# Quarter-array rotary scores and an even split of the query latents in an eight-core attention and expert block

**Profiler page.** The page is one execution under the profiler, slowest core; times in us unless marked ns, Lnnn a source line. Parts: engine busy times, 40 slices in busy tenths (PEclk is TensorE's granted clock), DMA queues, the critical chain, the costliest instruction groups (busy, mean ns, idle before and its releaser), DMA issues.

```text
span 436.1 us, 5524 instructions; the slowest of 8 cores (431.1 to 436.1 us)
## 1 busy us (share of the span) xinstructions
PE 347.2 (80%) x2090; PEld 189.4 (43%) x2090; DVE 232.4 (53%) x522; ACT 126.9 (29%) x327; POOL 83.2 (19%) x89
## 2 busy tenths in 40 slices
PE   1899999999999999999856571927776767677764
PEld 1677676776455485765533321313222222222221
DVE  2656164232768881122467298997745354545453
ACT  4543263552659442101300331231211111111110
POOL 0296100000000000000037030531623232322000
PEclk9899999999999999999987575875955555555555
DMA  8999999585791997689419999999999999999993
GB/s 189 316 340 330 331 263 354 188 253 192 234 316 74 319 325 237 216 307 332 171 56 295 326 334 337 337 342 347 335 348 316 330 344 342 340 345 345 343 318 116
DMA packets 15535, 125.20 MB, mean 287 GB/s; under 512 B 1775, under 2 KB 2159, under 8 KB 3860
## 3 DMA queue, kind: packets, MB, share of 16 engines
q0 software_dynamic: 9504, 68.16, 46.5%
q1 hardware_dynamic: 5564, 55.40, 38.9%
q10 hardware_dynamic: 440, 1.27, 1.0%
HBM read 124.56 MB, written 0.27 MB: 286 GB/s over the span
## 4 chain that ended last, share of the span: by engine, by line
PE 52%; DMA 28%; DVE 9%; issue 6%; another core or an unknown queue 2%; ACT 1%; POOL 0%; SPq 0%; DVEq 0%; POOLq 0%; ACTq 0%
DMA stash<-in_experts,chosen 14%; PE wide_bank L457 13%; PE wide_bank L477 12%; DMA ring<-in_experts,chosen 11%; PE wide_bank L706 3%; DMA x_room<-in_xT 3%; PE wide_bank L854 3%; PE wide_bank L484 3%; PE wide_bank L492 2%; PE wide_bank L863 2%; PE wide_bank L532 2%; PE wide_bank L714 2%; DVE region_c L1493 1%; PE wide_bank L829 1%
## 5 line engine op out<-in xcount | busy, mean ns | idle before, releaser
L854 PE MATMUL wide_bank<-h_part,tail 64*128 64x512 f32 x256 | 67.6, 615 | 40.3 <-DVE region_b L1493 38.7
L854 PEld LDWEIGHTS wide_bank<-h_part,tail 64*128 64x128 f32 x256 | 29.4, 268 | 82.9 <-issue 77.9
L1147 ACT ACTIVATE region_b<-region_b 128x1 f32<-128x1 f32 x64 | 13.0, 203 | 143.9 <-DVE region_b L1493 141.7
L1493 DVE CUSTOM_DVE_ANT_0 region_c<-ring,wide_bank 128x1024 f32<-128x1024 f32 x30 | 36.6, 1220 | 30.5 <-DMA ring<-in_experts,chosen 28.6
L477 PE MATMUL wide_bank<-x_part,w_part 128*128 128x512 f32 x192 | 45.6, 394 | 0.0
L443 POOL DMA_INDIRECT squares<-in_experts,chosen x6 | 5.7, 954 | 197.7 <-DVE chosen L1456 176.3
L477 PEld LDWEIGHTS wide_bank<-x_part,w_part 128*128 128x128 f32 x192 | 35.5, 188 | 9.5 <-issue 1.5
L443 POOL DMA_INDIRECT ring<-in_experts,chosen x30 | 28.4, 948 | 46.5 <-PE wide_bank L863 43.4
L1159 DVE TENSOR_TENSOR w_part<-ring,w_part 128x1024 fp32r<-128x1024 f32 x10 | 12.9, 1293 | 36.6 <-ACT w_part L904 36.6
L863 PE MATMUL wide_bank<-ring,region_c 128*32 128x256 f32 x240 | 28.1, 555 | 0.0
L492 PE MATMUL wide_bank<-x_part,w_part 128*128 128x512 f32 x48 | 15.1, 483 | 11.0 <-ACT x_part L904 11.0
(11 more groups left out here) (285 smaller groups left out, 573.1 us busy)
## 6 DMA issues: line engine op xcount, KB each, us to landing
ring<-in_w SPq DMA_DIRECT2D x13, 2048.0 KB, 13.7
x_room<-in_w SPq DMA_DIRECT2D x3, 2048.0 KB, 14.6
late<-in_w SPq DMA_DIRECT2D x2, 2048.0 KB, 15.8
ring<-in_w SPq DMA_DIRECT2D x2, 1536.0 KB, 14.1
ring<-in_w SPq DMA_DIRECT2D x4, 512.0 KB, 11.4
ring<-in_xtok SPq DMA_DIRECT2D x1, 2048.0 KB, 9.8
region_a<-in_w SPq DMA_DIRECT2D x1, 2048.0 KB, 10.7
x_room<-in_xT SPq DMA_DIRECT2D x3, 512.0 KB, 12.5
```

What stands on the lines that cost most here:

```text
L854: last = mm(bank[2 * (i % 2) + g], selector[own, i % SELECTORS, :], h2_part[k][own, :], start=(k == 0), stop=(k == 1))
L1147: nc.scalar.activation(gelu[:, i:i + 1], dots[:, i:i + 1], ACT.Gelu).then_inc(gelued, 1)
L1493: v.tensor_tensor_reduce(product, expert_rows(i)[:, 0:D], wide_bank[i % 2][:], 1.0, 0.0, ALU.mult, ALU.add, dots[:, i:i + 1]).then_inc(dot ...
```

**Starting point.**

| what | value |
|---|---|
| median of 3 runs | 437.66 us (437.29 to 438.07) |
| profiled execution | 437.94 us; span of its slowest core 436.1 us |
| spans of the 8 cores | 431.1 to 436.1 us |
| mean granted TensorE clock of core 2, the slowest | 0.801 of full |
| TensorE (PE) busy | 347.2 us, 80% |
| VectorE (DVE) busy | 232.4 us, 53% |
| ScalarE (ACT) busy | 126.9 us, 29% |
| chain that ended last | PE 52%, DMA 28%, DVE 9%, issue 6% |

**Reference program.**

```python
cq = rms_norm(cq, mla_q_latent_norm[l])                   # 384 query latents of a token
qb = jnp.einsum('bsr,rc->bsc', cq, mla_w_uq[l]).reshape(b, s, MLA_HEADS, MLA_QK_DIM)   # 8 x (128 + 64)
q_nope, q_rope = qb[..., :MLA_NOPE_DIM], qb[..., MLA_NOPE_DIM:]
q_rope = apply_rope(q_rope, cos[:, None, :], sin[:, None, :])
...
k_rope = apply_rope(kr, cos, sin)                         # one rotated key of 64 for all heads
k_rope = jnp.broadcast_to(k_rope[:, :, None, :], (b, s, MLA_HEADS, MLA_ROPE_DIM))
qb = rms_norm(jnp.concatenate([q_nope, q_rope], axis=-1), mla_q_norm[l])
kb = rms_norm(jnp.concatenate([k_nope, k_rope], axis=-1), mla_k_norm[l])
yb = causal_attention(qb, kb, vb)                         # 512 tokens (axes swapped first)
...
x = x + peer(h2, peer_w_query[l], peer_sub_keys[l], peer_u[l], peer_v[l])
```

**Change tried.**

- **Scores.** The rotated queries of two head pairs lie one above the other in 128 partitions, and the rotated key is held twice, in partitions 0 to 63 and 64 to 127. A new function `mla_scores` makes the scores of two pairs of heads together: four unrotated products, then four rotated ones, each in another quarter (64 rows by 64 columns) of the array. It takes both banks, and is called once before the transposes of the key latents and once after.
- **Turning the rotated queries.** Two transposes of 128 columns replace four of 64.
- **Query latents.** The 384 columns of the latent product are divided into two halves of 192 where they were 256 and 128. ScalarE's two copies and two squares become one each; its three copies of transposed latents become four. The host reorders the rows and columns of the weight of the queries, and the gains, to match.
- VectorE squares the queries in two instructions instead of one.

```diff
-    cq, cqT = sb("cq", [P, 2 * P]), sb("cqT", [P, QC, OWN])
+    cq, cqT = sb("cq", [P, HALF_RANK]), sb("cqT", [P, QC, OWN])
...
-        kr_sq, kr_gained = early("kr_sq", [ROPE, T]), early("kr_gained", [ROPE, T])
-        q, qnT, qrT = early("q", [P, PAIRS, MLA_QK]), early("qnT", [P, PAIRS, P]), early("qrT", [ROPE, PAIRS, P])
+        kr_sq, kr_gained = early("kr_sq", [ROPE, T]), early("kr_gained", [P, T])
+        q, qnT, qrT = early("q", [P, 2, 2 * MLA_QK]), early("qnT", [P, PAIRS, P]), early("qrT", [P, PAIRS // 2, P])
...
-            def scores(a):
+            def da_scores(a):
                 dest = bank[a % 2]
                 if a >= 2:
                     pe.wait_ge(scaled, a - 1)
                 own = [slice(g * OWN, (g + 1) * OWN) for g in range(2)]
-                if a < DA_TILES:
-                    for g in range(2):
-                        last = mm(dest[own[g], :], qaT[:, a, own[g]], ka[:, 2 * a + g, :], start=True, stop=True)
-                else:
-                    j = a - DA_TILES
+                for g in range(2):
+                    last = mm(dest[own[g], :], qaT[:, a, own[g]], ka[:, 2 * a + g, :], start=True, stop=True)
+                last.then_inc(scored, 1)
+
+            def mla_scores(pair):
+
+                own = [slice(g * OWN, (g + 1) * OWN) for g in range(2)]
+                for j in range(2 * pair, 2 * pair + 2):
+                    a = DA_TILES + j
+                    pe.wait_ge(scaled, a - 1)
                     pe.wait_ge(k_out, square_no(K_NOPE + 2 * j + 1) + 1)
                     for g in range(2):
-                        mm(dest[own[g], :], qnT[:, j, own[g]], kn[:, 2 * j + g, :], start=True, stop=False)
-                    for g in range(2):
-                        last = mm(dest[own[g], :], qrT[:, j, own[g]], kr_gained[:], start=False, stop=True)
-                last.then_inc(scored, 1)
+                        mm(bank[a % 2][own[g], :], qnT[:, j, own[g]], kn[:, 2 * j + g, :], start=True, stop=False)
+                for g in range(2):
+                    for row in range(2):
+                        j, col = 2 * pair + row, (row + g) % 2
+                        rows = slice(row * ROPE, (row + 1) * ROPE)
+                        last = mm(bank[(DA_TILES + j) % 2][own[col], :], qrT[rows, pair, own[col]], kr_gained[rows, :],
+                                  start=False, stop=True)
+                        if g == 1:
+                            last.then_inc(scored, 1)
...
-                mm(bank[0][0:OWN, 0:2 * P], hoT[:, c, :], w[:, c, 0:2 * P], start=(c == 0), stop=(c == DC - 1))
-                last = mm(bank[0][OWN:P, 0:P], hoT[:, c, :], w[:, c, 2 * P:3 * P], start=(c == 0), stop=(c == DC - 1))
+                for g in range(2):
+                    last = mm(bank[0][g * OWN:(g + 1) * OWN, 0:HALF_RANK], hoT[:, c, :],
+                              w[:, c, g * HALF_RANK:(g + 1) * HALF_RANK], start=(c == 0), stop=(c == DC - 1))
             last.then_inc(cq_mm, 1)
...
-            pe.wait_ge(cq_sq, 2)
+            pe.wait_ge(cq_sq, 1)
             pe.wait_ge(tok_out, 1)
             mm(bank[1][:, 0:1], twin, small[:, 0:1], start=True, stop=True).then_inc(cq_pair, 1)
             key_product(K_CKV + 1)
             pe.wait_ge(cq_done, 1)
-            for b in range(2):
-                last = nc.tensor.transpose(bank[1][:, (b + 1) * P:(b + 2) * P], cq[:, b * P:(b + 1) * P], ident)
-            last.then_inc(cqT_mm, 1)
+            nc.tensor.transpose(bank[1][:, P:2 * P], cq[:, 0:P], ident)
+            nc.tensor.transpose(bank[1][0:OWN, 2 * P:3 * P], cq[:, P:HALF_RANK], ident).then_inc(cqT_mm, 1)
...
-            mm(bank[1][0:ROPE, :], twin[:, 0:ROPE], kr[:], start=True, stop=True).then_inc(kr_mm, 1)
+            mm(bank[1], twin, kr[:], start=True, stop=True).then_inc(kr_mm, 1)
...
-                        last = nc.tensor.transpose(bank[6][:, j * P:(j + 1) * P], q[:, j, 0:NOPE], ident)
+                        last = nc.tensor.transpose(bank[6][:, j * P:(j + 1) * P],
+                                                   q[:, j // 2, j % 2 * NOPE:(j % 2 + 1) * NOPE], ident)
                     last.then_inc(qT_mm, 1)
-                    for j in range(PAIRS):
-                        last = nc.tensor.transpose(bank[7][0:ROPE, j * P:(j + 1) * P], q[:, j, NOPE:MLA_QK], ident)
+                    for k in range(2):
+                        last = nc.tensor.transpose(bank[7][:, k * P:(k + 1) * P], q[:, k, 2 * NOPE:2 * MLA_QK], ident)
...
-            scores(DA_TILES)
-            scores(DA_TILES + 1)
+            mla_scores(0)
             turn_probs(2)
             turn_probs(3)
-            scores(DA_TILES + 2)
             pe.wait_ge(k_mean, CKV_TILE + 1 + PAIRS)
             for r in range(RC):
                 for b in range(TB):
@@ -689,7 +699,7 @@
                     last = nc.tensor.transpose(bank[4 + at // 4][:, (at % 4) * P:(at % 4 + 1) * P],
                                                ckv[:, r, b * P:(b + 1) * P], ident)
             last.then_inc(ct_mm, 1)
-            scores(DA_TILES + 3)
+            mla_scores(1)
...
-            copy(cq[0:OWN, :], bank[0][0:OWN, 0:2 * P]).then_inc(cq_out, 1)
-            copy(cq[OWN:P, 0:P], bank[0][OWN:P, 0:P]).then_inc(cq_out, 1)
-            nc.scalar.activation(q_tmp[0:OWN, 0:2 * P], bank[0][0:OWN, 0:2 * P], ACT.Square,
-                                 accum_out=small[0:OWN, 0:1]).then_inc(cq_sq, 1)
-            nc.scalar.activation(q_tmp[OWN:P, 0:P], bank[0][OWN:P, 0:P], ACT.Square,
-                                 accum_out=small[OWN:P, 0:1]).then_inc(cq_sq, 1)
+            copy(cq[:], bank[0][:, 0:HALF_RANK]).then_inc(cq_out, 1)
+            nc.scalar.activation(q_tmp[:, 0:HALF_RANK], bank[0][:, 0:HALF_RANK], ACT.Square, accum_out=small[:, 0:1]
+                                 ).then_inc(cq_sq, 1)
...
-            for c, (col, lat) in enumerate(((P, 0), (2 * P, 1), (P + OWN, 2))):
-                copy(cqT[:, c, :], bank[1][:, col:col + OWN], gain(G_QLAT + lat)).then_inc(cqT_out, 1)
+            for c in range(2):
+                copy(cqT[:, c, :], bank[1][:, P + c * OWN:P + (c + 1) * OWN], gain(G_QLAT + c)).then_inc(cqT_out, 1)
+            for g in range(2):
+                copy(cqT[g * OWN:(g + 1) * OWN, 2, :], bank[1][0:OWN, 2 * P + g * OWN:2 * P + (g + 1) * OWN],
+                     gain(G_QLAT + 2 + g, OWN)).then_inc(cqT_out, 1)
...
-                copy(q[:, 2 * s:2 * s + 2, :], bank[6 * (1 - s)][:, 0:384].rearrange("p (j n) -> p j n", j=2)
-                     ).then_inc(uq_out, 1)
+                copy(q[:, s, :], bank[6 * (1 - s)][:, 0:2 * MLA_QK]).then_inc(uq_out, 1)
...
-            copy(kr_gained[:], bank[1][0:ROPE, :], rope_gain[:]).then_inc(kr_done, 1)
+            copy(kr_gained[:], bank[1], rope_gain[:]).then_inc(kr_done, 1)
...
-                    copy(qrT[:].rearrange("p j n -> p (j n)"), bank[7][0:ROPE, :]).then_inc(qT_out, 1)
+                    copy(qrT[:].rearrange("p j n -> p (j n)"), bank[7][:, 0:2 * P]).then_inc(qT_out, 1)
...
-            first, second = q[:, :, NOPE:NOPE + ROPE // 2], q[:, :, NOPE + ROPE // 2:MLA_QK]
-            over = lambda table: table.unsqueeze(1).to_broadcast([P, PAIRS, ROPE // 2])
+            q_nope = q[:, :, 0:2 * NOPE].rearrange("p s (k n) -> p s k n", k=2)
+            q_rope = q[:, :, 2 * NOPE:2 * MLA_QK].rearrange("p s (k n) -> p s k n", k=2)
+            first, second = q_rope[:, :, :, 0:ROPE // 2], q_rope[:, :, :, ROPE // 2:ROPE]
+            over = lambda table: table.unsqueeze(1).unsqueeze(1).to_broadcast([P, 2, 2, ROPE // 2])
+            rotated = [turn[:, k].rearrange("p (s k) n -> p s k n", s=2) for k in range(4)]
             for k, (x, table) in enumerate(((first, cos_q), (second, sin_q), (first, sin_q), (second, cos_q))):
-                chain.add(v.tensor_tensor(turn[:, k], x, over(table), ALU.mult))
+                chain.add(v.tensor_tensor(rotated[k], x, over(table), ALU.mult))
             chain.sync()
-            chain.add(v.tensor_tensor(first, turn[:, 0], turn[:, 1], ALU.subtract))
-            chain(v.tensor_tensor(second, turn[:, 2], turn[:, 3], ALU.add))
+            chain.add(v.tensor_tensor(first, rotated[0], rotated[1], ALU.subtract))
+            chain(v.tensor_tensor(second, rotated[2], rotated[3], ALU.add))
             view = q_tmp[:].rearrange("p (j n) -> p j n", j=PAIRS)
-            v.tensor_tensor(view, q[:], q[:], ALU.mult).then_inc(q_turned, 1)
+            squared = view.rearrange("p (s k) n -> p s k n", s=2)
+            chain.add(v.tensor_tensor(squared[:, :, :, 0:NOPE], q_nope, q_nope, ALU.mult))
+            v.tensor_tensor(squared[:, :, :, NOPE:MLA_QK], q_rope, q_rope, ALU.mult).then_inc(q_turned, 1)
+            chain.sync()
...
-    uq = slots(a["mla_w_uq"][0], 2, 2)
+    uq_cols = np.arange(MLA_HEADS * MLA_QK).reshape(MLA_HEADS // 2, 2, MLA_QK)
+    uq_cols = np.concatenate([uq_cols[:, :, :NOPE].reshape(MLA_HEADS // 2, -1),
```

(45 more changed lines are left out.)

**Effect.** About level: a run takes 0.4% less time than it did.

The changed kernel takes 436.31 us (median of 8 runs) against 437.75 us of the kernel before beside it; the ratio of the two is 0.996, with a 95% interval of 0.9945 to 0.9975, or 1.1 to 2.4 us less. Disturbed executions, in which two to four cores ran 10 to 38 us longer at a lower clock, are left out of every ratio and mean span here.

The account below looks back on a forecast made before the run. TensorE was taken to bound the kernel from query latents to attention's end; 2.2 us (rotated scores), 0.9 (latents) and 0.2 (transposes) make 3.3, less a 0.8 us bank wait, 2.5 us net: 435.2 us, range 434.0 to 436.8 us.

Parts of the forecast that it names:

- latents: 192 in place of 256 columns a half: Query latent product on TensorE: 2.75 us with 192 columns a half against 3.67 us with 256, saving 0.9 us.
- two transposes in place of four: Transposes of the rotated queries on TensorE: two of four at 0.11 us each saved, 0.2 us.
- rotated products in quarters (2.0), and fewer changes of the array's split (0.15): Rotated scores on TensorE: two groups replace four, 2.0 us; one or two fewer split changes, 0.15 us; taken as 2.2 us.
- the new wait for the bank: Before the fourth score tile: TensorE wants the bank at 146.2 us, VectorE frees it about 147.0; about 0.8 us given back.
- at the first token product: Net gain after the attention scores: TensorE's 3.3 us less the 0.8 us wait, 2.5 us, moving the gather phase forward.
- the weights land ahead of their use, nothing else takes it: Behind the scores: weights arrive before they are needed, so nothing else should take the net gain of 2.5 us.
- The quarters run side by side: Rotated scores: row halves of the array overlap, as read from 64-row expert products at 0.26 us against unrotated 0.215 us.
- The strongest way to the other side: Scores: quarters run in turn, holding both banks delays VectorE by more than the latents' 1.1 us; 438.3 us, slower's chance 0.05.

**Why the prediction was right, and too hopeful.**

The prediction was 435.2 us, 2.5 us less than before, in a range of 434.0 to 436.8 us. The kernel took 436.31 us, by the ratio 1.75 us less than the kernel before (1.1 to 2.4 us by its interval). The main cause is plain: **TensorE, which worked without a gap from the query latents to the scores, does 3.2 us less there; it waits 1.03 us of that for VectorE to empty a PSUM bank, and the 2.16 us that are left bring forward the gathers of the expert rows, and with them the end of the cores.** Repeated beside the kernel before on a second chip, the changed kernel's mean span over the 8 cores was 431.94 us against 434.16 us, 2.22 us less. Of the 0.75 us by which the forecast was too hopeful, 0.34 us lie in the steps up to the first product with the token rows; the rest, between that point and the slowest core's time, is within the noise.

Step by step, with times measured on each core from the first transpose of the token factors (from there to the first product with the token rows it was 84.65 us before and 82.49 us after):

| step of the prediction | forecast, us | measured, us |
|---|---|---|
| latents: 192 in place of 256 columns a half | 0.9 | 0.85 |
| two transposes in place of four | 0.2 | 0.23 |
| rotated products in quarters (2.0), and fewer changes of the array's split (0.15) | 2.2 | 2.13 (1.10 and the wait), about 1.6 and 0.5 |
| the new wait for the bank | -0.8 | -1.03 |
| at the first token product | 2.5 | 2.16 |
| the weights land ahead of their use, nothing else takes it | 0 | 0.04 lost |

- **The quarters run side by side: right, on weak evidence, and with a lucky sum.** With all rotated products put back into the upper 64 rows, and the rest of the change kept, a group of eight took 1.86 us from its start to the next group's, where four quarters take 1.02 us, and the time to the first token product rose by 0.84 us. By the Trainium skill (TensorEngine Tiling (Array Packing), Theoretical Speedup), a short dimension of 64 gives up to twice the speed; the trace agrees, with 1.8 times. The forecast had taken the overlap from the products of the expert stage with 64 rows, 0.26 us each, set beside unrotated scores at 0.215 us. Those two are not alike: the first ran at a granted clock of 0.50 (226.5 to 228.6 us on core 2 of the kernel before) and on operands declared as another type (float32r), the second at 1.00. Nor were the two parts of its 2.2 us right. The same run has grouping without quarters, and there TensorE's work was 0.5 us less than latents and transposes explain; the quarters add 1.6 us. The forecast had 0.15 and 2.0 us; the errors cancel.
- **The even split of the latents: right.** With the split undone alone, 0.85 us came back.
- **The wait for the bank: foreseen, but too small.** The fourth score tile needs the bank that VectorE empties when it has scaled the second. The step that failed is the term "that wait gives back about 0.8 us"; it gave back 1.03 us. In the profiled execution after, whose slowest core reaches this stage 0.96 us later than that of before, TensorE wanted the bank at 147.07 us, VectorE had scaled the tile at 148.04 us and TensorE started at 148.10 us. With the 0.96 us taken off, VectorE finished 1.06 us earlier than before, where 1.1 us was forecast. The forecast took TensorE's arrival 0.1 us too late and VectorE's release 0.08 us too early, and left out the 0.06 us from the end of the scaling to the first product; together that is the 0.2 us. The other 0.1 us is the latents and the rotated products, both taken a little too high.
- **What the wait is.** VectorE moved by what TensorE saves ahead of the scores and no more, so what the first pair of tiles saves by its quarters is spent waiting: without the quarters the wait was 0.27 us. The bank is only its face. With the fourth tile in a bank of its own, the idle time ahead of it vanished, and 1.02 us of it stood ahead of the next transposes, for which VectorE had yet to empty another bank; the time to the first token product fell by only 0.19 us. With VectorE's two copies moved ahead of its second tile as well, the idle time went, and the time to the first token product fell to 81.43 us, 1.06 us under the changed kernel; 0.49 us came back behind it, in part where transposes wait for ScalarE. VectorE worked without a gap from 142.3 to 150.2 us, and the order of its queue set when TensorE got its banks. The Trainium skill (TensorEngine Tiling (Array Packing), PSUM Bottleneck) says that tiling speeds up TensorE but not the emptying of PSUM; the 1.03 us of this trace agree.
- **The strongest way to the other side** (quarters in turn, a longer hold of the banks, 438.3 us) did not come about: the quarters overlap. Its price doesn't hold either. With the grouping kept and no overlap of the row halves, the wait was 0.27 us and the kernel took 435.9 us, against 437.0 us of the kernel before on the same chip, 1.2 us less by the ratio.
- **From 2.16 us to the measured time.** The metric is the slowest of 8 cores, and cores differ at the outset by 3 us (the factor transposes began at 64.3 to 67.5 us in one execution). The mean over the cores moves by what TensorE saves, 2.22 us; the ratio of the slowest core's time, 0.996 and 0.9958 in the two sets of runs, is 1.75 and 1.84 us, with intervals up to 2.4 and 2.5 us that hold the 2.2. On the second chip the slowest core's span lay 1.80 us above the mean before and 2.02 us after (standard errors 0.15 and 0.25 us), and the part of the time outside that span rose from 1.84 to 2.18 us (0.02 and 0.15 us), which no run explains. Whether the slowest core gains a little less than the mean stays open.

**What to carry to other kernels.**

When one engine is bound and another empties its PSUM banks, write down for each bank when the first wants it and when the second gives it back, and compare the two after the saving, for the bank behind the next one too: taking one bank's wait away moved it two groups on. Products that fill 64 rows and 64 columns were worth bringing together in fours here, but bringing them together meant holding two banks at once, and the price was set by the other engine's queue. Before durations of two groups of instructions are compared, look at the granted clock of both stretches. On many cores, measure a change of 2 us by intervals between two marks on each core; they agreed within 0.03 us here, where the time of the whole kernel had intervals 1.3 to 2.0 us wide over 4 to 10 runs.

**What the runs showed of the hardware.**

- Quarters share the array. At a granted clock of 1.00, eight fp32 instructions of 64 rows by 64 columns with 512 columns to stream took 1.86 us from their start to the next group's in two quarters, and 1.02 us in four. Sixteen over the whole array, also fp32 with 512 columns, took 0.44 us each in the kernel before (7.03 us in all, from 166.96 us on core 2).
- In the kernel before, a group of four instructions with 512 columns in two column halves took 0.86 us in the chain behind a group with the same split of the array, and 1.01 us behind another split. The Trainium skill (TensorEngine Tiling (Array Packing), Key Properties) says that a change of the tiling mode drains TensorE; the 0.15 us agree with that, though no run here takes them apart.
- Two cores of one execution could start the same stage 3 us apart and yet spend the same 84.65 us in it to a hundredth.
